# Moving small vector work to GpSimd, squares to two engines, transposes per token tile, and one weight split in a decoder layer

### What does this kernel compute?

```python
h = rms_norm(x, attn_norm_g)                  # x: 256 x 1024
q, k, v, u, g = split(h @ w_in)               # w_in: 1024 x 5632; u: 512 wide
# diagonal state space branch on u, 32 groups of 64 complex states
dt = exp(log_step); mag = exp(lr * dt)
ab = mag * (cos(li * dt) + 1j * sin(li * dt))
coef = (ab - 1) / (lr + 1j * li)
bb = coef * b                                 # inputs weighted by coef
states = associative_scan(ab, u @ bb)
y = real(states @ c) + d * u
...
# differential attention on q, k, v; gated sum; w_out; hierarchical MoE (32 experts); embedding gate
```

### What does the change do?

The sum of squares of the second token tile is taken on VectorE, the first stays on ScalarE. VectorE signals each scaled tile by itself, and TensorE transposes all of tile 0 before tile 1. VectorE makes four chunks of `al`, then the first `wlo` (`split_lo(0)`), then the other four chunks; before, `split_lo(0)` came first. The start values, powers, coefficients and doublings go from VectorE to GpSimd, operation for operation, after its router loads; three new semaphores tie them to their users.

```diff
             pool.wait_ge(xsq, 1)
+            pool.wait_ge(xsq_dve, 1)
             inv_root(nrm[:, 0:2], 2, D, xrs)
...
+            pool.wait_ge(den_done, 1)
+            pool.wait_ge(trig, 1)
+            st.add(g.tensor_copy(pw[:, 0, 0, :], V(7)))
+            st.do(g.tensor_copy(pw[:, 1, 0, :], V(5)))
+            st.add(tt_(V(16), V(3), V(7), ALU.mult))
...
+            tt_(V(8), V(9), V(9), ALU.mult).then_inc(mag_done, 1)
+            pool.wait_ge(mag_done, 1)
...
+            for n in range(1, CH):
+                st.add(tt_(V(3 - n), T4[0][:, n - 1], T4[1][:, n - 1], ALU.subtract))
+                st.add(tt_(V(7 - n), T4[2][:, n - 1], T4[3][:, n - 1], ALU.add))
+            st.wait()
+            g.tensor_copy(att[:, 0:1], V(7)[:, 0:1]).then_inc(par_done, 1)
+            for i in range(LEVELS):
+                c, s = pw[:, 0, i, :], pw[:, 1, i, :]
+                st.add(tt_(nrm[:, 32:48], c, c, ALU.mult))
+                st.add(tt_(nrm[:, 48:64], s, s, ALU.mult))
+                st.do(tt_(att[:, 16:32], c, s, ALU.mult))
+                st.add(tt_(pw[:, 0, i + 1, :], nrm[:, 32:48], nrm[:, 48:64], ALU.subtract))
+                ins = g.tensor_scalar(pw[:, 1, i + 1, :], att[:, 16:32], 2.0, None, ALU.mult)
+                st.do(ins)
+            g.tensor_copy(att[:, 1:2], pw[:, 1, LEVELS, 0:1]).then_inc(pw_done, 1)
...
             act.wait_ge(x_in, 32)
-            square_sums((xn[:, 0], xn[:, 1]), xin, 0, xsq)
+            e.activation(xn[:, 0], xin[:, 0], ACT.Square, accum_out=nrm[:, 0:1]).then_inc(xsq, 1)
...
+            dve.wait_ge(x_in, 32)
+            w.tensor_tensor_reduce(out=xn[:, 1], in0=xin[:, 1], in1=xin[:, 1], scale=1.0, scalar=0.0, op0=ALU.mult,
+                                   op1=ALU.add, accum_out=nrm[:, 1:2]).then_inc(xsq_dve, 1)
...
             for t in range(T):
-                ins = w.tensor_scalar(xn[:, t], xin[:, t], nrm[:, t:t + 1], None, ALU.mult)
-            ins.then_inc(xnd, 1)
-            split_lo(0)
+                w.tensor_scalar(xn[:, t], xin[:, t], nrm[:, t:t + 1], None, ALU.mult).then_inc(xnd, 1)
...
                 for k, bank in enumerate(banks):
+                    if base == 0 and k == 2:
+                        split_lo(0)
                     dve.wait_ge(ah_done, base + 2 * k + 2)
...
-            for i in range(LEVELS):
-                c, s = pw[:, 0, i, :], pw[:, 1, i, :]
...
             def weighted_b(k):
 
                 if k == 0:
+                    dve.wait_ge(par_done, 1)
                     dve.wait_ge(bc_in, 64)
...
+            dve.wait_ge(pw_done, 1)
             for i in range(5):
                 table(i)
...
-            pe.wait_ge(xnd, 1)
-            transposes(xn, xt_banks0, xt_pe)
+            for t in range(T):
+                pe.wait_ge(xnd, t + 1)
+                for k, bank in enumerate(xt_banks0):
+                    for q in range(2):
+                        ins = m.transpose(bank[:, q * S + t * P:q * S + t * P + P], xn[:, t, 2 * k + q::KC], ident[:])
+                    if t == T - 1:
+                        ins.then_inc(xt_pe, 1)
```

More of the change, by code:

```diff
@@ L265, in build @@
         consts = sem("consts")
-        xsq = sem("xsq")
+        xsq, xsq_dve = sem("xsq"), sem("xsq_dve")
+        pw_done, par_done = sem("pw_done"), sem("par_done")
+        den_done = sem("den_done")
         xrs = sem("xrs")
@@ L503, in _, with V, tt_ @@
             rload(wrb[:, NG:36], a["b_router_expert"][0].rearrange("n e -> (n e)").partition_broadcast(P))
+            def V(i):
+                return ss[:, i, :]
+            def tt_(o, x, z, op):
+                return g.tensor_tensor(o, x, z, op)
+            lr, li = col[:, C_LR:C_LR + 16], col[:, C_LI:C_LI + 16]
+            pool.wait_ge(den_done, 1)
+            pool.wait_ge(trig, 1)
+            st.add(g.tensor_copy(pw[:, 0, 0, :], V(7)))
+            st.do(g.tensor_copy(pw[:, 1, 0, :], V(5)))
@@ new lines, in _ @@
+            st.add(tt_(V(16), V(3), V(7), ALU.mult))
+            st.add(tt_(V(20), V(3), V(5), ALU.mult))
+            st.do(tt_(V(9), V(3), V(3), ALU.mult))
+            st.add(g.tensor_scalar(V(10), V(16), -1.0, None, ALU.add))
+            st.add(tt_(V(1), V(16), V(16), ALU.mult))
+            st.add(tt_(V(2), V(20), V(20), ALU.mult))
+            st.do(tt_(V(4), V(16), V(20), ALU.mult))
+            st.add(tt_(V(12), V(10), lr, ALU.mult))
+            st.add(tt_(V(13), V(20), li, ALU.mult))
@@ new lines, in _, with by2 @@
+            st.add(tt_(V(14), V(20), lr, ALU.mult))
+            st.add(tt_(V(15), V(10), li, ALU.mult))
+            st.add(tt_(V(17), V(1), V(2), ALU.subtract))
+            st.do(g.tensor_scalar(V(21), V(4), 2.0, None, ALU.mult))
+            st.add(tt_(V(12), V(12), V(13), ALU.add))
+            st.add(tt_(V(14), V(14), V(15), ALU.subtract))
+            A12, A1, A2 = (lambda r: ss[:, 16 + 4 * r:18 + 4 * r, :]), V(16), V(17)
+            sq = ss[:, 1:8, :]
+            def by2(x):
+                return x.unsqueeze(1).to_broadcast([P, 2, 16])
@@ new lines, in _ @@
+            st.add(tt_(ss[:, 0:2, :], A12(0), by2(V(17)), ALU.mult))
+            st.add(tt_(ss[:, 2:4, :], A12(1), by2(V(21)), ALU.mult))
+            st.add(tt_(ss[:, 4:6, :], A12(0), by2(V(21)), ALU.mult))
+            st.do(tt_(ss[:, 6:8, :], A12(1), by2(V(17)), ALU.mult))
+            st.add(tt_(V(12), V(12), V(8), ALU.mult))
+            st.add(tt_(V(14), V(14), V(8), ALU.mult))
+            st.add(tt_(ss[:, 18:20, :], ss[:, 0:2, :], ss[:, 2:4, :], ALU.subtract))
+            st.do(tt_(ss[:, 22:24, :], ss[:, 4:6, :], ss[:, 6:8, :], ALU.add))
@@ new lines, in _, with by3 @@
+            tt_(V(8), V(9), V(9), ALU.mult).then_inc(mag_done, 1)
+            pool.wait_ge(mag_done, 1)
+            T4 = [tt[:].rearrange("p a n -> p (a n)")[:, 48 * q:48 * q + 48].rearrange("p (n j) -> p n j", n=3)
+                  for q in range(4)]
+            def by3(x):
+                return x.unsqueeze(1).to_broadcast([P, 3, 16])
+            st.add(tt_(T4[0], ss[:, 16:19, :], by3(V(12)), ALU.mult))
+            st.add(tt_(T4[1], ss[:, 20:23, :], by3(V(14)), ALU.mult))
+            st.add(tt_(T4[2], ss[:, 16:19, :], by3(V(14)), ALU.mult))
@@ new lines, in _ @@
+            st.add(tt_(T4[3], ss[:, 20:23, :], by3(V(12)), ALU.mult))
+            st.add(g.tensor_copy(V(3), V(12)))
+            st.do(g.tensor_copy(V(7), V(14)))
+            for n in range(1, CH):
[11 more added lines that the diff above has]
+                st.do(ins)
@@ L913, in _ @@
             st.do(tt_(V(8), V(8), V(9), ALU.add))
-            st.do(w.reciprocal(V(8), V(8)))
+            w.reciprocal(V(8), V(8)).then_inc(den_done, 1)
             split_lo(1)
@@ L919, in _ @@
             st.add(w.memset(magt[:, :, 0:1], 0.0))
-            st.add(w.tensor_copy(pw[:, 0, 0, :], V(7)))
-            st.do(w.tensor_copy(pw[:, 1, 0, :], V(5)))
-            for i in range(LEVELS):
-                c, s = pw[:, 0, i, :], pw[:, 1, i, :]
[L924 to L929, removed]
+            st.wait()
             split_lo(2)
@@ L934, in _ @@
                 .then_inc(ptl_done, 1)
[L937 to L964, removed]
@@ L965, in _ @@
-            tt_(V(8), V(9), V(9), ALU.mult).then_inc(mag_done, 1)
-            split_lo(3)
[L969 to L983, removed]
+            split_lo(3)
             tt_reader = []
```

### What does the profiler show before the change?

The page is one execution under the profiler, slowest core; times in us unless marked ns, Lnnn a source line. Parts: engine busy times, 40 slices in busy tenths (PEclk is TensorE's granted clock), DMA queues, the critical chain, the costliest instruction groups (busy, mean ns, idle before and its releaser), DMA issues.

```text
span 645.9 us, 10031 instructions
## 1 busy us (share of the span) xinstructions
PE 598.4 (93%) x3559; PEld 508.7 (79%) x3559; DVE 514.6 (80%) x756; ACT 427.0 (66%) x632; POOL 36.8 (6%) x64
## 2 busy tenths in 40 slices
PE   3999999899799899995899999999999999999787
PEld 2988878789799799774788877888778877888565
DVE  4999845876887666668499989999899989999752
ACT  6469775755877944371577778777877778777541
POOL 6002202000011100020000000000000000000000
PEclk9999998899999999996899999999999999999999
DMA  9985423232334346532099999999999998999101
GB/s 239 316 306 180 131 84 113 66 125 90 113 131 131 131 155 245 189 130 66 21 316 363 357 370 333 328 348 373 352 301 355 370 375 319 327 366 340 67 0 66
DMA packets 55285, 145.13 MB, mean 225 GB/s; under 512 B 10033, under 2 KB 10386, under 8 KB 55250
## 3 DMA queue, kind: packets, MB, share of 16 engines
q1 hardware_dynamic: 54906, 144.49, 64.5%
q0 software_dynamic: 288, 0.17, 0.4%
q10 hardware_dynamic: 56, 0.01, 0.0%
HBM read 143.60 MB, written 1.05 MB: 224 GB/s over the span
## 4 chain that ended last, share of the span: by engine, by line
PE 78%; DVE 10%; ACT 6%; issue 4%; DMA 1%; SPq 1%; POOL 0%; ACTq 0%; DVEq 0%
PE pj L1412 18%; PE pj L1414 17%; PE pj L1413 17%; PE sc L1412 4%; PE sc L1414 4%; PE sc L1413 4%; PE pj L1756 2%; DVE wlo L855 1%; ACT whi L538 1%; PE ov L1575 1%; PE tp L1802 1%; PE sc L1556 1%; PE sc L1547 1%; DVE tt L894 1%; PE sc L1538 1%
## 5 line engine op out<-in xcount | busy, mean ns | idle before, releaser
L855 DVE TENSOR_TENSOR wlo<-raw,whi 128x2048 fp32r<-128x2048 f32 x134 | 304.9, 2287 | 32.1 <-ACT whi L538 31.9
L538 ACT ACTIVATE whi<-raw 128x2048 fp32r<-128x2048 f32 x134 | 256.4, 1917 | 46.1 <-PE pj L1414 25.5
L1412 PE MATMUL pj<-whi,hgh 128*128 128x512 f32 x256 | 104.0, 406 | 0.0
L1414 PE MATMUL pj<-whi,hgl 128*128 128x512 f32 x256 | 101.9, 398 | 0.0
L1413 PE MATMUL pj<-wlo,hgh 128*128 128x512 f32 x256 | 101.6, 397 | 0.0
L1412 PE MATMUL pj<-whi,ah 128*128 128x512 f32 x160 | 65.3, 408 | 1.5 <-DVE al L882 1.5
L1413 PE MATMUL pj<-wlo,ah 128*128 128x512 f32 x160 | 63.6, 397 | 0.0
L1414 PE MATMUL pj<-whi,al 128*128 128x512 f32 x160 | 63.5, 397 | 0.0
L1414 PEld LDWEIGHTS pj<-whi,hgl 128*128 128x128 f32 x256 | 48.6, 190 | 11.5
L1412 PEld LDWEIGHTS pj<-whi,hgh 128*128 128x128 f32 x256 | 48.9, 191 | 10.5 <-DVE hgl L894 0.5
L1413 PEld LDWEIGHTS pj<-wlo,hgh 128*128 128x128 f32 x256 | 48.6, 190 | 10.1
(11 more groups left out here) (312 smaller groups left out, 1032.9 us busy)
## 6 DMA issues: line engine op xcount, KB each, us to landing
raw<-in_w_exp_gate_dram SPq DMA_DIRECT2D x64, 512.0 KB, 4.5
raw<-in_w_exp_up_dram SPq DMA_DIRECT2D x64, 512.0 KB, 5.9
raw<-in_w_exp_down_dram SPq DMA_DIRECT2D x64, 512.0 KB, 5.2
raw<-in_w_in_dram SPq DMA_DIRECT2D x44, 512.0 KB, 5.0
raw<-in_w_attn_up_dram SPq DMA_DIRECT2D x8, 512.0 KB, 4.4
raw<-in_w_out_dram SPq DMA_DIRECT2D x8, 512.0 KB, 4.7
raw<-in_w_ple_gate_dram SPq DMA_DIRECT2D x8, 512.0 KB, 6.4
raw<-in_w_ssm_up_dram SPq DMA_DIRECT2D x4, 512.0 KB, 4.4
```

Of the source, the lines that this page charges most:

```text
L538: e.activation(whi[:, i % NSPL, :], raw[:, i % NRAW, :], ACT.Copy).then_inc(hi_done, 1)
L855: w.tensor_tensor(wlo[:, i % NRAW, :], raw[:, i % NRAW, :], whi[:, i % NSPL, :].bitcast(F32), ALU.subtract).then_inc(lo_done, 1)
L1412: m.matmul(o, lh, rh, start=start, stop=False, skip_group_check=True)
L1414: return m.matmul(o, ll, rh, start=False, stop=stop, skip_group_check=True)
```

### How long did it take before?

| | before |
|---|---|
| median of 3 runs | 652.3 us (647.13 to 652.65) |
| profiled execution, its own time | 647.91 us |
| span of the profile | 645.9 us |
| TensorE matmul busy | 598.4 us (93%) |
| VectorE busy | 514.6 us (80%) |
| ScalarE busy | 427.0 us (66%) |
| GpSimd busy | 36.8 us (6%) |
| squares on ScalarE | two, 5.45 to 7.6 us |
| 16 token transposes on TensorE | 10.45 to 14.13 us |
| first projection matmul | begins at 17.35 us, after 2.37 us of waiting for `al` |
| cosine and sine on ScalarE done | 21.3 us |

### What was predicted before the run?

TensorE was taken as the bound, almost without pause from its first projection matmul at 17.35 us. 652.3 + 1.0 - 0 = 653.3, less some tenths absorbed by later waits, gave 652.9 us, range 647.5 to 657.

### Did it help?

Change in run time: +0.35%.

The changed kernel took 649.93 us (median of 20 runs, 645.76 to 654.11), the kernel before 647.41 us (20 runs beside them, 644.02 to 652.65): a ratio of 1.0035, 95% interval 1.0019 to 1.0052. By the ratio that is 2.3 us slower (1.2 to 3.4 by its interval); the two medians lie 2.5 us apart. The 652.3 us known at first was the median of only three runs and lies 4.9 us above the one of twenty.

The account below looks back on a forecast made before the run.

Parts of the forecast that it names:

- the earlier scaling gains nothing: Start of the span: scaling starts about 0.9 us earlier, but ah copies wait for the first weight piece until 11.97 us.
- VectorE makes four `al` to 14.3, `wlo` to 16.6 and four `al` to 18.2 us: VectorE before the projections: the new order starts TensorE at about 18.35 instead of 17.35 us, 1.0 us later.
- 75 GpSimd operations at 0.31 us each run from 21.2 to 44.5 us: Small operations moved to GpSimd end just ahead of the tables at 45.38 us: nothing gained, a small wait may come.
- The sum: Whole kernel: 652.3 + 1.0 - 0 = 653.3, less some tenths for later waits, gives 652.9 us, no change by 1%.
- The term for absorption by waits: TensorE after its later start: later waits absorb some tenths of the 1.0 us shift, from 653.3 to 652.9 us.
- The base: Time of the kernel before, from which the forecast was summed: 652.3 us; its three times span 5.5 us.

### Why was the prediction wrong?

The main cause of the 2.3 us is the new order of `al` and the first weight split on VectorE. TensorE's first projection matmul needs all eight `al` and the first `wlo`; the change put the 2.28 us `wlo` between them, where VectorE is the last wait, instead of in front, where it would have been idle. The first matmul moved from 17.35 to 18.32 us. With this order alone in the kernel before, TensorE stayed 1.1 to 1.2 us late at every place looked at up to 300 us; over the eight combinations of the three parts (order, squares with tile-wise transposes, GpSimd) the order is worth 0.31%, 2.0 us (uncertain by 1.2), the only part clear of zero; and a delay lengthened to 3.49 us cost 4.1 us. The direct test was too wide to confirm it: the changed kernel with the old order put back took 1.0029 of the time before (0.9999 to 1.0059), against 1.0035 with the new order. Of the 2.0 us, 1.0 us is the later start; where the other 1.0 us comes from is open.

- **The step that the earlier scaling gains nothing, since the `ah` copies begin at 11.97 us in either kernel.** Right: 11.90 us. Squares and tile-wise transposes alone took 1.0012 of the time before (0.9981 to 1.0042).
- **The step that VectorE makes four `al` to 14.3, `wlo` to 16.6 and four `al` to 18.2 us, so that TensorE starts at 18.35 us.** Right, each within 0.1 us: `wlo` began at 14.32, the last `al` ended at 18.17, TensorE began at 18.32 us.
- **The step that 75 GpSimd operations at 0.31 us each run from 21.2 to 44.5 us, just ahead of the tables, with no gain and perhaps a small wait.** The count was right and the price too low: they ran from 22.45 to 49.96 us, 0.37 us each. The start was late because the parameters they need come after `al`, which ended 1.0 us later. Three of them took 2.26 to 2.30 us each beside a `wlo` on VectorE; without those three the mean is 0.29 us. The tables began at 49.99 us instead of 45.38. That TensorE doesn't wait for it was right: its waits from 60 to 340 us are as long as before within 0.1 us, and with the GpSimd part alone the kernel took 0.9994 of the time before (0.9969 to 1.0019).
- **The sum: 1.0 us for the later start, less some tenths (0.4 us in the figure given) where later waits absorb the shift, so +0.6 us.** This is the step that failed. The time moved by +2.3 us (1.2 to 3.4). The term for absorption by waits should have been nothing: the waits near 96 and 300 us are for work that follows TensorE's own results, so they moved with it, 1.39 and 6.1 us long in either kernel. Something was won back in the first 96 us, where the lag shrank from 0.97 to 0.58 us, but not by a wait: both profiled executions reached full speed near the same time, 23.4 and 23.6 us, and the later start had fewer slow matmuls behind it. With the order alone it did not shrink, as full speed came only at 24.6 us. And then the lag grew: in two later stretches the changed kernel had more time at 1.2 GHz (0.77 against 0.89 of full speed over 15 us, and 0.89 against 1.00), and it became 3.51 us. In the sum stood a deduction of 0.4 us where the order's part of the time came out 1.0 us above its 1.0 us of later start.
- **A term was missing: the clock.** Projection matmuls 0.21 us apart at the start and 0.12 us apart from 23.4 us on were in the trace before the change, and the sum had no line for it. The Trainium skill, page "TensorE: Matmul & The Clock Gate", section "What's actually happening", says that the array's clock has a full and a half level, chosen by how busy TensorE has recently been. The traces agree on the two levels (0.12 and 0.21 us a matmul), and the stretches below full speed from 95 to 130 us hold waits of TensorE of 1.39 and 2.17 us. Which executions fall into more of the slow stretches they don't settle: with TensorE's idle time ahead of the projections filled by 18 unused transposes, the full level was there at once (0.12 us a matmul from 18.3 us on), later stretches came out both slower (0.66 against 0.83 of full speed in 95 to 105 us) and faster (0.89 against 0.77 in 115 to 130 us), and the time fell by 0.5 us, inside the uncertainty, from 1.0035 to 1.0027 of the kernel before. The order's 2.0 us less the 1.0 us of its start leaves 1.0 us for this, which is inside the uncertainty of 1.2 us. The single executions of the eight kernels point the same way, with a mean lag of 1.2 us near 96 us and 3.2 us near 300 us for the four with the order. That the order brings more slow stretches is possible and not shown.
- **The base.** 652.3 us was the median of three runs; twenty gave 647.41. The forecast of 652.9 us was 3.0 us above the measured 649.93 for that reason, although the move it forecast was too small.

What stays open besides: GpSimd's part came out at 0.14% over the eight kernels (uncertain by 0.18%), with 1.0067 where it stood with the order but without squares and tiles, and 1.0035 with all three. In the changed kernel no wait of TensorE explains it, and it may be chance.

### What carries over to other kernels?

Before reordering two jobs of an engine, ask which one another engine waits for last, and which fits into a time when this engine would stand idle anyway: here the 2.3 us split was free in front and cost 1.0 us in the middle. Where one engine then runs almost without pause, expect a late start to come through whole, as the 3.49 us did here (4.1 us, 2.6 to 6.2), and don't subtract anything for waits on chains that the same engine feeds. With runs of one kernel 8 us apart, differences of 2 us need all the on/off combinations of the parts, or a lengthened delay, and a base from more than three runs.

### What did the runs show of the hardware?

Small GpSimd operations stood still until the end of a VectorE subtraction with two inputs in SBUF. Timeline after, VectorE and GpSimd:

```profile
25.82 2.35 DVE L924 TENSOR_TENSOR wlo<-raw,whi 128x2048 fp32r<-128x2048 f32 x1 [2.52 <-ACT whi L607]
25.99 2.30 POOL L530 TENSOR_SCALAR ss<-ss 128x16 f32<-128x16 f32 x1
...
38.02 2.30 DVE L924 TENSOR_TENSOR wlo<-raw,whi 128x2048 fp32r<-128x2048 f32 x1
38.13 2.26 POOL L512 TENSOR_TENSOR att<-osq 128x16 f32<-128x16 f32 x1
...
42.58 2.30 DVE L924 TENSOR_TENSOR wlo<-raw,whi 128x2048 fp32r<-128x2048 f32 x1
42.71 2.29 POOL L570 TENSOR_SCALAR osq<-att 128x16 f32<-128x16 f32 x1
...
45.92 0.25 POOL L570 TENSOR_SCALAR osq<-att 128x16 f32<-128x16 f32 x1
```

Three times a GpSimd operation on 16 elements per partition that began during `wlo` ended within 0.12 us of the end of `wlo` (28.29, 40.39 and 45.00 against 28.17, 40.32 and 44.88 us); with no `wlo` beside it the third of them took 0.25 us. These `wlo` took 2.30 to 2.35 us, against 2.29 us for the first one of the kernel before. The Trainium skill, page "SBUF — State Buffer", section "Who interferes with whom", says that a VectorE instruction with two SBUF inputs contends with a GpSimd instruction that reads SBUF. It also says that the shared ports are an exclusive lock, and that the order of issue decides who blocks. These rows agree: `wlo` began first each time, and the GpSimd operation took the delay.

The granted clock of a stretch can be missing from the record. These are 17 to 23 us of the kernel before, and then of the changed one:

```profile
17.00:23.00 6.00, 5.65 (x26) 1.00 1.03 240
```

```profile
17.00:23.00 6.00, 4.68 (x22) 0.50 1.03 287
```

The first says full speed, but the matmuls there are 0.21 us apart, as in the second. The pitch of the matmuls is what to go by in the first 25 us, and the mean clock of two whole spans (0.981 and 0.970) can't be compared without it.
